# Reordering the high and low weight products in the gate and up projections

**Profiler page.** One profiled execution on the slowest core, in us unless ns is written; L12 is line 12 of the kernel. 1 busy time (PEld: TensorE's weight loads), 2 busy tenths in 40 slices (PEclk: granted clock), 3 DMA queues, 4 the chain that ended last, 5 costly groups with the idle time before them and its releaser, 6 DMA issues.

```text
span 1180.9 us, 17170 instructions
## 1 busy us (share of the span) xinstructions
PE 1142.3 (97%) x6750; PEld 992.2 (84%) x6750; DVE 786.6 (67%) x990; ACT 536.1 (45%) x696; POOL 35.1 (3%) x49
## 2 busy tenths in 40 slices
PE   6899999899999999998999999999999999999997
PEld 4788888799878888888988788888899887888886
DVE  4766666746667666666677676666766766766665
ACT  4534334446654334335566543343345665433432
POOL 0000000000000000001200000000030000000000
PEclk9899999999999999998999999999999999999999
DMA  9565656664337555575623375556763234665560
GB/s 286 186 213 183 206 181 201 195 210 140 114 115 231 187 191 194 197 214 155 198 76 105 116 236 187 191 191 199 214 179 117 94 108 143 198 194 181 183 205 36
DMA packets 167672, 205.14 MB, mean 174 GB/s; under 512 B 19983, under 2 KB 150535, under 8 KB 167618
## 3 DMA queue, kind: packets, MB, share of 16 engines
q1 hardware_dynamic: 167618, 204.40, 53.7%
HBM read 203.22 MB, written 1.16 MB: 173 GB/s over the span
## 4 chain that ended last, share of the span: by engine, by line
PE 91%; DVE 3%; SPq 2%; ACT 2%; issue 1%; POOL 1%; DMA 0%; DVEq 0%; POOLq 0%; ACTq 0%
PE bank L1296 27%; PE bank L1300 14%; PE bank L1270 13%; PE bank L1271 13%; PE bank L1272 13%; PE bank L1487 3%; PE bank L1499 2%; PE bank L1379 1%; ACT junk L626 1%; PE bank L1509 1%; POOL rstd L564 1%; PE bank L1701 1%; DVE xn L907 1%; DVE x L889 1%; PE bank L1644 1%
## 5 line engine op out<-in xcount | busy, mean ns | idle before, releaser
L615 ACT ACTIVATE whi<-raw 128x2048 fp32r<-128x2048 f32 x177 | 339.0, 1916 | 414.0 <-PE bank L1300 271.4
L879 DVE TENSOR_TENSOR wlo<-raw,whi 128x2048 fp32r<-128x2048 f32 x177 | 405.7, 2294 | 162.9 <-ACT whi L615 162.8
L1296 PE MATMUL bank<-h_both,whi 128*128 128x512 f32 x1376 | 327.6, 390 | 0.0
L1296 PEld LDWEIGHTS bank<-h_both,whi 128*128 128x128 f32 x1376 | 255.0, 188 | 50.8
L1300 PEld LDWEIGHTS bank<-h_both,wlo 128*128 128x128 f32 x1376 | 176.7, 191 | 6.9
L1300 PE MATMUL bank<-h_both,wlo 128*128 128x256 f32 x1376 | 178.8, 283 | 0.0
L1270 PE MATMUL bank<-whi,o_hi 128*128 128x512 f32 x448 | 176.0, 393 | 0.6 <-DVE o_lo L1088 0.6
L1271 PE MATMUL bank<-wlo,o_hi 128*128 128x512 f32 x448 | 174.9, 390 | 0.0
L1272 PE MATMUL bank<-whi,o_lo 128*128 128x512 f32 x448 | 174.4, 389 | 0.0
L1270 PEld LDWEIGHTS bank<-whi,o_hi 128*128 128x128 f32 x448 | 84.3, 188 | 18.4 <-issue 2.3
L1272 PEld LDWEIGHTS bank<-whi,o_lo 128*128 128x128 f32 x448 | 84.1, 188 | 18.0
(11 more groups left out here) (154 smaller groups left out, 1146.8 us busy)
## 6 DMA issues: line engine op xcount, KB each, us to landing
raw<-in_w_gate_up SPq DMA_DIRECT2D x44, 1024.0 KB, 5.0
raw<-in_w_down SPq DMA_DIRECT2D x44, 1024.0 KB, 4.8
raw<-in_w_gate SPq DMA_DIRECT2D x22, 1024.0 KB, 5.3
raw<-in_w_up SPq DMA_DIRECT2D x22, 1024.0 KB, 5.2
raw<-in_w_in SPq DMA_DIRECT2D x20, 1024.0 KB, 6.1
raw<-in_w_o SPq DMA_DIRECT2D x12, 1024.0 KB, 4.8
raw<-in_w_kv SPq DMA_DIRECT2D x8, 1024.0 KB, 5.5
raw<-in_w_q SPq DMA_DIRECT2D x4, 1024.0 KB, 5.8
```

The costliest lines, as they stand in the source:

```text
L615: act.activation(whi[:, s, :], raw[:, s, :], ACT.Copy).then_inc(hi_ready, 1)
L879: dve.tensor_tensor(wlo[:, s, :], raw[:, s, :], whi[:, s, :].bitcast(F32), ALU.subtract).then_inc(lo_ready, 1)
L1296: pe.matmul(bank[bk + jj][:, :], hi[:, kc, jj * P:(jj + 1) * P], h_both[:, kc, :, :].rearrange("p a t -> p (a t)"), start=(kc == 0), stop= ...
```

**Timings so far.**

- time, median of 3: 1183.08 us (1182.94 to 1186.98)
- profiled execution, its own time: 1182.94 us
- span of the profile: 1180.9 us
- TensorE matmul busy (PE): 1142.3 us, 97%, 6750 instructions
- TensorE weight load busy (PEld): 992.2 us, 84%, 6750 instructions
- VectorE busy (DVE): 786.6 us, 67%
- ScalarE busy (ACT): 536.1 us, 45%
- DMA, mean: 174 GB/s
- granted TensorE clock, mean: 0.989 of full speed
- chain that ended last: PE 91%, DVE 3%, SPq 2%, ACT 2%, the rest 2% or less

**Computes.**

```python
def swiglu(h, w_gate_up, w_down):          # first stack, D_FF = 2816
    gu = h @ w_gate_up
    gate, up = jnp.split(gu, 2, axis=-1)
    return (jax.nn.silu(gate) * up) @ w_down

# first stack, per layer
x = x + swiglu(rmsnorm(x, norm_ffn[layer]), w_gate_up[layer], w_down[layer])
# second stack, per layer
h = rms_norm(x, ffn_norm[l])
x = x + (jax.nn.silu(h @ w_gate[l]) * (h @ w_up[l])) @ w_down[l]
```

**Patch.**

`both_halves` now does one output piece per call. In it each chunk's 512-column matmul with `whi` is followed at once by the 256-column matmul with `wlo` of the same chunk, so that the two widths alternate. `h_both` is laid out with all of `h_hi` ahead of all of `h_lo`; the 512 columns that a matmul reads are now two runs of 256 that lie 8 KB apart in each partition, where they were one run of 512. The count and the shapes of the matmuls, the semaphores and the points where they are raised stay as they were.

```diff
-        h_both = sb("h_both", [P, KC, 2, T], F32R)
-        h_hi, h_lo = h_both[:, :, 0, :], h_both[:, :, 1, :]
+        h_both = sb("h_both", [P, 2, KC, T], F32R)
+        h_hi, h_lo = h_both[:, 0], h_both[:, 1]
...
-            def both_halves(n, bk, jjs=range(2)):
+            def both_halves(n, bk, jj):
 
                 hi, lo = w8(n)
-                for jj in jjs:
-                    for kc in range(KC):
-                        pe.matmul(bank[bk + jj][:, :], hi[:, kc, jj * P:(jj + 1) * P],
-                                  h_both[:, kc, :, :].rearrange("p a t -> p (a t)"), start=(kc == 0), stop=False)
-                for jj in jjs:
-                    for kc in range(KC):
-                        mm = pe.matmul(bank[bk + jj][:, T:2 * T], lo[:, kc, jj * P:(jj + 1) * P], h_hi[:, kc, :],
-                                       start=False, stop=(kc == KC - 1))
+                cols = slice(jj * P, (jj + 1) * P)
+                for kc in range(KC):
+                    pe.matmul(bank[bk][:, :].rearrange("p (a t) -> p a t", a=2), hi[:, kc, cols], h_both[:, :, kc, :],
+                              start=(kc == 0), stop=False)
+                    mm = pe.matmul(bank[bk][:, T:2 * T], lo[:, kc, cols], h_hi[:, kc, :], start=False, stop=(kc == KC - 1))
                 return mm
...
-                return both_halves(n, bk, (1,))
+                return both_halves(n, bk + 1, 1)
...
-                used(both_halves(u0 + 1, ACC[2]))
+                for jj in range(2):
+                    mm = both_halves(u0 + 1, ACC[2] + jj, jj)
+                used(mm)
...
-                        used(both_halves(u0 - 1 + u, 2 * u))
+                        for jj in range(2):
+                            mm = both_halves(u0 - 1 + u, 2 * u + jj, jj)
+                        used(mm)
```

**Outcome.** New time over old: 1.0069, so slower.

The changed kernel takes 1193.14 us at the median (1191.4 to 1196.62, 6 runs); the kernel before, run beside it, takes 1183.55 us. The two medians lie 9.6 us apart. The ratio over all fast runs on record, 23 of the changed kernel, is 1.0069, with a 95% interval from 1.0055 to 1.0083: slower by 0.7%.

What follows compares the result with a forecast made beforehand. The prediction took TensorE, busy for 97% of the span, to bound the kernel. Its sum, 1,376 x (348 - 348) = 0 us, left the time near 1183 us, with a range of 1175 to 1192 us.

Steps and rivals of the forecast that it cites:

- the change acts on TensorE alone: Feed-forward loop: TensorE is busy for 97% of the span, no matmul or semaphore moves, so only distances between starts can matter.
- the read in two runs is free: Wide matmuls reading moving columns in strided runs: no cost, as matmuls doing so last 379 ns, like those with one run.
- the sum, 1,376 x (348 - 348) = 0 us: Feed-forward matmul pairs: alternating keeps 228 ns wide and 120 ns narrow, 348 ns a pair, so the time stays near 1183 us.
- the switches are free: Changes of width in the old order: the first wide matmul starts in step behind the last narrow one, and the reverse.
- The second argument: Each weight load still runs under the matmul ahead: a wide one's under 120 ns, a narrow one's under 228 ns.
- The way to end slower: Each change of width or of run read costs about 10 ns: 1,376 x 10 ns = 14 us, 1197 us; chance 0.16.
- The way to end faster: Narrow matmuls, freed from their own weight load, take 114 ns instead of 120: 8 us, 1175 us; chance 0.12.

**Why the prediction was wrong.**

**The main cause.** The kernel became slower because wide matmuls (512 columns) and narrow ones (256) now alternate one by one. In that order a wide matmul takes 236.1 ns from its start to the next, where it took 227.7 ns in a run of 16; a narrow one gains a little, 116.8 against 119.5 ns. A pair of one wide and one narrow costs 352.9 instead of 347.2 ns, and 1,376 x 5.7 ns = 7.8 us is nearly the whole growth of the span (8.0 us). With the new order alone, in the old layout, the kernel took 1191.62 us (ratio to the kernel before 1.0062, 1.0037 to 1.0086); with the new layout alone 1184.52 us (1.0001, 0.9986 to 1.0016).

**That the change acts on TensorE alone was right.** The idle time before both groups of matmuls is 0.0 in both kernels, the busy times of VectorE and ScalarE stayed within 0.4 us, and the count of matmuls is the same.

**That the read in two runs is free was right,** though it was argued from the records of other matmuls, a median beside a mean. With that read and the old order 16 wide matmuls take 3.66 us, against 3.65 us before.

**The step that failed** is the sum, 1,376 x (348 - 348) = 0 us. It took the distance of each width from runs of 16 like matmuls and kept it for the alternating order. The term in the bracket measured 5.7 ns. Two arguments stood behind it, and both fall short.

The first was that the switches are free, as the first wide matmul starts in step behind the last narrow one. It does, but the price of the switch falls behind that start, on the first wide matmul's own distance and the next four. The trace of the kernel before has two kinds of wide runs: those behind a narrow run, as at 1008.86 us, where 16 wide matmuls take 3.65 us, and those behind the down projection, whose matmuls have 512 columns too:

```profile
1019.67 0.39 PE L1272 MATMUL bank<-whi,o_lo 128*128 128x512 f32 x1
1019.89 3.79 PE L1296 MATMUL bank<-h_both,whi 128*128 128x512 f32 x16
1023.52 0.76 PE L1300 MATMUL bank<-h_both,wlo 128*128 128x256 f32 x5
```

Here 16 wide matmuls take 1023.52 - 1019.89 = 3.63 us (the window ends at 1024 us, within the narrow run behind them). Over all 48 runs of 16 behind a narrow run the first five wide matmuls take 233.3, 235.9, 228.3, 232.5 and 230.8 ns and the others 226.7 ns, a loss of 27 ns a run; in the 36 runs behind the down projection all take 226.7 ns. So the loss was there before the change, spread over 16 pairs.

The second argument was that each weight load keeps the matmul ahead of it to run under. The timeline of the changed kernel, with the weight loads (PEld):

```profile
1050.11 0.40 PE L1296 MATMUL bank<-h_both,whi 128*128 128x512 f32 x1
1050.12 0.19 PEld L1298 LDWEIGHTS bank<-h_both,wlo 128*128 128x128 f32 x1
1050.35 0.28 PE L1298 MATMUL bank<-h_both,wlo 128*128 128x256 f32 x1
1050.35 0.19 PEld L1296 LDWEIGHTS bank<-h_both,whi 128*128 128x128 f32 x1
1050.46 0.40 PE L1296 MATMUL bank<-h_both,whi 128*128 128x512 f32 x1
```

Each load starts with the matmul ahead of it, as the argument has it, though the record of the load for a wide matmul (1050.35 to 1050.54 us) ends after that matmul's start (1050.46). This does not settle the price: with the narrow matmul widened to 448 columns, whose stream of some 198 ns outlasts the load's record of 188 ns, the wide record was still 397 ns.

**The way to end slower had the mechanism and not the size.** It put 10 ns on each pair for changes of width that long runs hide, and came to 1197 us; a pair grew by 5.7 ns, and the kernel took 1193.14 us. Its sum counted one change for each pair, where the alternating order has two. It also left out that the old order loses time in its narrow runs. Against the pure streams (226.7 ns for 512 columns, measured where all are of that width, and as an estimate half of it, 113.4 ns, for 256) the kernel before paid 227.7 - 226.7 = 1.0 ns for each wide and 119.5 - 113.4 = 6.1 ns for each narrow matmul, 7.1 ns a pair: the first narrow matmul behind a wide one took 113.3 ns, the second 119.2 and all others of the run 120.0. The alternating order pays 9.4 and 3.4 ns, 12.8 ns a pair. With two wide and then two narrow ones it is 6.2 and 1.8 ns, 8.0 ns a pair, and the kernel took 1184.53 us (ratio 1.0003, 0.9990 to 1.0015).

**The way to end faster came true in part, for the narrow matmuls alone.** It let them fall from 120 to 114 ns behind a wide one; they fell from 119.5 to 116.8 ns, 2.7 ns of gain, while the wide ones lost 8.4 ns.

**What the cause is not, and what stays open.** It is not the PSUM bank: with neighbours in different banks the kernel took 1193.24 us. It is not the exchange of `whi` and `wlo` as weights: with both matmuls of 512 columns and the same exchange, both records were 389 ns and both steps 226.7 ns. It is not the clock, granted at 0.989 of full speed before and 0.990 after. It is the unlike widths in alternation: a pair carries 10 to 13 ns over its streams whether the narrow one has 256, 384 or 448 columns (352.9 - 340.1, 407.4 - 396.7, 437.4 - 425.1), and 0 at 512. What in the engine does this was not found.

By the Trainium skill, "TensorE: Matmul & The Clock Gate", section "Back-to-back issue gap", the gap of an isolated matmul at the full clock is about N / 2.4 + 2.5 ns. An estimate worked out from that page's figure is 216 and 109 ns, 325 ns a pair whatever the order. The traces here, at 0.99 of full speed, have 347.2 ns in runs and 352.9 ns in alternation: the measurement decides, and the distance depends on the neighbours' widths.

**What to carry to other kernels.**

In a kernel like this one keep matmuls of one width together, in groups of two at least: one-by-one alternation of 512 and 256 columns cost 5.7 ns a pair more than runs of 16, and groups of two cost 0.9 ns a pair more, too little to show in the time. A step read from a run of like instructions is the price of that run, not of the instruction. Before it is used for another order, measure that order for a few instructions, or look in the trace at hand at the matmuls just behind a switch and not only at the mean of the run. In a kernel whose TensorE is busy for 97% of the span a few nanoseconds a matmul are the result: 1,376 x 5.7 ns is 0.7% of this one.

**What was not expected of the hardware.**

A matmul's time depends on the widths of those around it. Wide matmuls have records of 389 ns in a sequence of one width and 398 ns in alternation with 256 columns. Behind a run of 16 narrow matmuls the first five wide ones took up to 9 ns longer (235.9 against 226.7 ns), and a narrow one right behind a wide run took 113.3 ns where the later ones took 120.0. Two wide ones followed by two narrow ones cost 348.1 ns a pair, not halfway between 347.2 and 352.9 ns but near the lower end, so what the order costs does not grow in step with the number of switches.
